# A hybrid decoder step: wx in four loads, vectors on SyncE's queue, later row loads, and reordered instruction queues

## The edit

The eight loads of wx become four (1, 1, 2 and 4 steps of 128 features) and the eight of the first x block five. The load of the vectors moves from ScalarE's queue to the head of SyncE's. The first four row loads wait for the last wx load instead of the second, and the row loads after them wait until the third pair of the second x block has landed. The orders of the calls on SyncE, TensorE, ScalarE and VectorE change. No arithmetic changes. The diff shows the loads and the first part of each engine's new order; the orders further on are permuted in the same way.

```diff
--- before.py
+++ after.py
@@ -55,10 +55,11 @@
 RING_S = 6
 XC = 4
 XH = 8
-HEAD_PARTS = tuple((i, i + 1) for i in range(8))
-HEAD_BUSY = 1
+WX_PARTS = ((0, 1), (1, 2), (2, 4), (4, 8))
+X0_PARTS = ((0, 1), (1, 2), (2, 4), (4, 6), (6, 8))
+HEAD_BUSY = 3
 PAIRS = ((0, 2), (2, 4), (4, 6), (6, 8))
-X_PARTS = (HEAD_PARTS, PAIRS, PAIRS)
+X_PARTS = (X0_PARTS, PAIRS, PAIRS)
 RING = 3
 OUT_PARTS = ((0, 8), (8, 15), (15, 22))
 
@@ -283,7 +284,7 @@
         raw_in = [sem(f"raw_in{i}") for i in range(2 * RING)]
         whi_ready = sem("whi_ready")
         w_ready = sem("w_ready")
-        wx_in = [sem(f"wx_in{i}") for i in range(len(HEAD_PARTS))]
+        wx_in = [sem(f"wx_in{i}") for i in range(len(WX_PARTS))]
         wxhi_ready = sem("wxhi_ready")
         wxlo_ready = sem("wxlo_ready")
         x_in = [[sem(f"x_in{b}_{i}") for i in range(len(parts))] for b, parts in enumerate(X_PARTS)]
@@ -432,6 +433,8 @@
 
         @block.sync
         def _(sp):
+            sp.dma_start(vec[:, :], vecs).then_inc(vec_in, 16)
+
             def load_unit(n):
                 k, before = ring_slot(n)
                 if before is not None and before < N_SPLIT:
@@ -464,9 +467,6 @@
             load_x(0, 2)
             load_x(0, 3)
             load_x(0, 4)
-            load_x(0, 5)
-            load_x(0, 6)
-            load_x(0, 7)
             load_x(1, 0)
             load_x(1, 1)
             load_x(1, 2)
@@ -476,12 +476,12 @@
             load_x(2, 1)
             load_x(2, 2)
             load_unit(0)
+            load_unit(1)
+            load_unit(2)
             load_last(1)
-            load_unit(1)
             load_last(2)
+            load_x(2, 3)
             load_last(3)
-            load_x(2, 3)
-            load_unit(2)
             load_unit(3)
             load_unit(4)
             load_unit(5)
@@ -544,6 +544,8 @@
                 n = P if m < SEQ // P else DT
                 if k == 0:
                     pool.wait_ge(wx_in[HEAD_BUSY], 16)
+                if k == BLK // P:
+                    pool.wait_ge(x_in[1][2], 16)
                 if k < BLK // P:
                     pool.dma_start(row0[:, k, :], x_tok[m * P:m * P + n, :]).then_inc(row0_in[k], 16)
                     return
@@ -582,9 +584,9 @@
             load_rows(12)
             load_rows(13)
             load_rows(14)
+            load_consts(0, 9)
             load_rows(15)
             load_rows(16)
-            load_consts(0, 9)
             load_residual()
             pool.wait_ge(in_read, U_V + 1)
@@ -759,6 +761,7 @@
 
             def smp_attend():
                 pe.wait_ge(smp_dve, 4)
+                pe.wait_ge(v_ready, 1)
                 for g in range(NKV):
                     d = slice(g * HEAD, (g + 1) * HEAD)
                     MM(M0[d, 256:256 + R], vc[:, d], pcT[:, g, :], start=True, stop=False, skip_group_check=True)
@@ -806,29 +809,29 @@
             x_step(1, 2)
             x_step(1, 3)
             gates(0)
+            along(1)
             x_step(1, 4)
-            along(1)
             gates(1)
             x_step(1, 5)
+            gates(2)
             x_step(1, 6)
-            gates(2)
             x_step(1, 7)
             gates(3)
             x_step(2, 0)
             x_step(2, 1)
             gates(4)
             x_step(2, 2)
+            along(3)
+            gates(5)
             x_step(2, 3)
-            gates(5)
+            gates(6)
             x_step(2, 4)
-            along(3)
-            gates(6)
             x_step(2, 5)
             x_step(2, 6)
+            x_step(2, 7)
...
@@ -938,8 +941,7 @@
         def _(act):
             A = nc.scalar.activation
             chain = Chain(act, act_chain)
-            act.dma_start(vec[:, :], vecs).then_inc(vec_in, 16)
-            for j, (lo, hi) in enumerate(HEAD_PARTS):
+            for j, (lo, hi) in enumerate(WX_PARTS):
                 c = slice(lo * BLK, hi * BLK)
                 act.dma_start(raw_a[:, c], wx[:, c]).then_inc(wx_in[j], 16)
@@ -1122,76 +1124,76 @@
             act.wait_ge(vec_in, 16)
 
             x_tile(0)
-            x_tile(1)
             split_wx(0)
-            x_tile(2)
             split_wx(1)
             split_wx(2)
+            x_tile(1)
+            x_tile(2)
             split_wx(3)
             x_tile(3)
-            lam_exp()
             split_wx(4)
             x_tile(4)
+            lam_exp()
             split_wx(5)
             x_tile(5)
+            x_tile(6)
             rows(0)
-            x_tile(6)
-            rows(1)
             split_wx(6)
             x_tile(7)
+            x_tile(8)
+            x_tile(9)
+            x_tile(10)
+            rows(1)
+            x_tile(11)
+            x_tile(12)
+            x_tile(13)
...
@@ -1594,140 +1596,140 @@
 
 
             dve.wait_ge(vec_in, 16)
+            split_wx(0)
+            split_wx(1)
             setup_1()
-            split_wx(0)
+            split_wx(2)
             x_tile(0)
+            split_wx(3)
             x_tile(1)
             x_tile(2)
-            split_wx(1)
-            split_wx(2)
-            split_wx(3)
             x_tile(3)
+            split_wx(4)
+            x_tile(4)
+            split_wx(5)
+            x_tile(5)
             setup_2()
-            x_tile(4)
-            split_wx(4)
-            x_tile(5)
-            split_wx(5)
-            split_wx(6)
             x_tile(6)
             x_tile(7)
+            split_wx(6)
+            x_tile(8)
             split_wx(7)
-            rstds(0)
-            x_tile(8)
-            z_block(0)
             x_tile(9)
-            tap(0)
             x_tile(10)
             x_tile(11)
+            x_tile(12)
+            rstds(0)
+            x_tile(13)
...
```

More of the change, by code:

```diff
@@ L820, in _ @@
             x_step(2, 2)
+            along(3)
+            gates(5)
             x_step(2, 3)
-            gates(5)
+            gates(6)
             x_step(2, 4)
-            along(3)
-            gates(6)
             x_step(2, 5)
             x_step(2, 6)
+            x_step(2, 7)
             along(2)
-            x_step(2, 7)
+            gates(7)
             x_step(3, 0)
-            gates(7)
             x_step(3, 1)
@@ L841, in _ @@
             x_step(4, 1)
+            gates(9)
             x_step(4, 2)
-            gates(9)
             x_step(4, 3)
@@ L861, in _ @@
             in_unit(4)
+            gates(16)
+            probs_T(0, 0)
             in_unit(5)
-            probs_T(0, 0)
             smp_scores()
-            gates(16)
+            gates(17)
             probs_T(0, 1)
             in_unit(6)
-            gates(17)
+            scores(2)
             probs_T(1, 0)
-            scores(2)
-            values_T()
-            probs_T(1, 1)
             gates(18)
             in_unit(7)
+            probs_T(1, 1)
             gates(19)
+            values_T()
             smp_probs_T()
@@ L880, in _ @@
             in_unit(8)
+            in_unit(9)
             probs_T(2, 0)
-            in_unit(9)
+            attend(1)
             probs_T(2, 1)
-            attend(1)
+            attend(2)
             probs_T(3, 0)
-            attend(2)
+            out_unit(0, 0, 2)
             probs_T(3, 1)
-            out_unit(0, 0, 2)
+            out_unit(2, 0, 2)
+            attend(3)
             out_unit(1, 0, 2)
-            attend(3)
-            out_unit(2, 0, 2)
             out_unit(3, 0, 2)
             out_unit(0, 2, 4)
-            out_unit(2, 2, 4)
+            out_unit(3, 2, 4)
             out_unit(1, 2, 4)
             out_unit(0, 4, 8)
+            out_unit(2, 2, 4)
             out_unit(1, 4, 8)
             out_unit(2, 4, 8)
-            out_unit(3, 2, 4)
             out_unit(3, 4, 8)
@@ L966, in split_wx @@
             def split_wx(kt):
-                part = [lo <= kt < hi for lo, hi in HEAD_PARTS].index(True)
+                part = [lo <= kt < hi for lo, hi in WX_PARTS].index(True)
                 act.wait_ge(wx_in[part], 16)
@@ L1157, in _ @@
             x_tile(16)
+            rows(6)
             x_tile(17)
-            rows(6)
             rows(7)
@@ L1162, in _ @@
             decay(0)
+            rows(8)
             x_tile(18)
-            rows(8)
             decay(1)
@@ L1167, in _ @@
             rows(9)
+            keep_along(1)
             x_tile(20)
+            decay(2)
             x_tile(21)
-            keep_along(1)
-            decay(2)
             rows(10)
@@ L1174, in _ @@
             rows(11)
+            rows(12)
             root(0)
-            rows(12)
             stds(2)
             decay(4)
+            keep_along(3)
             rows(13)
+            decay(5)
             rows(14)
             x_tile(22)
-            decay(5)
-            keep_along(3)
             x_tile(23)
+            decay(6)
+            x_tile(24)
+            x_tile(25)
             rows(15)
-            x_tile(24)
+            x_tile(26)
             rows(16)
             stds(3)
-            x_tile(25)
-            x_tile(26)
             x_tile(27)
```

(191 more changed lines are left out.)

19 lines of the change are left out of this document (6 added, 13 removed).

## The computation

```python
u = rmsnorm(x, g_mix)
z = u @ w_in + b_in                       # columns: q, k, v, xb (512), yb (512)
attn = sliding_window_attention(q, k, v, sinks)      # window 128
xc = causal_conv(xb, conv_w, conv_b)      # width 4
lru = rg_lru(xc, h0, w_a, b_a, w_i, b_i, lam)        # gates, then a scan over time
h = x + concat([attn, lru * gelu(yb)]) @ w_out + b_out
gate, up = split(rmsnorm(h, g_ffn) @ w_ffn_in)
y = rmsnorm(h + (silu(gate) * up) @ w_ffn_out, g_final)
```

## The kernel as it stood

| | before |
|---|---|
| time, median of 3 runs | 427.68 us (424.81 to 428.63) |
| the profiled execution's own time | 425.74 us |
| its span (slowest core) | 423.6 us |
| spans of the 8 cores | 419.0 to 423.6 us |
| TensorE busy | 402.2 us (95%) |
| VectorE busy | 311.7 us (74%) |
| ScalarE busy | 262.0 us (62%) |
| TensorE in the last of 40 slices of 10.6 us | 0 tenths |

### Profiler output for the unedited kernel

How to read it: one execution, slowest core, us unless ns; L and a number is a source line. 1 busy time by engine, 2 the same in 40 slices (tenths; PEclk the granted TensorE clock), 3 DMA queues, 4 the chain that set the end, 5 groups by cost and what they waited for, 6 DMA issues and landing times.

```text
span 423.6 us, 6920 instructions; the slowest of 8 cores (419.0 to 423.6 us)
## 1 busy us (share of the span) xinstructions
PE 402.2 (95%) x2674; PEld 354.2 (84%) x2674; DVE 311.7 (74%) x598; ACT 262.0 (62%) x451; POOL 21.2 (5%) x45
## 2 busy tenths in 40 slices
PE   8787999999999999998999999999999999999990
PEld 3666776777996886776999999999999999999990
DVE  2825968999999978789998777777777766555314
ACT  2537869999857789999777444544544545444301
POOL 0300100150000001000000000000000000000001
PEclk9999999999999999999999999999999999999997
DMA  7996599340003423229883665555455456552002
GB/s 173 320 278 184 190 278 343 134 140 0 2 1 86 119 95 117 69 91 272 268 233 123 201 198 196 165 188 186 173 191 193 160 160 226 180 183 96 2 0 101
DMA packets 20448, 66.85 MB, mean 158 GB/s; under 512 B 2668, under 2 KB 2828, under 8 KB 20416
## 3 DMA queue, kind: packets, MB, share of 16 engines
q1 hardware_dynamic: 15840, 53.52, 40.3%
q0 software_dynamic: 3280, 10.75, 7.9%
q10 hardware_dynamic: 1296, 2.15, 1.8%
HBM read 65.19 MB, written 1.34 MB: 157 GB/s over the span
## 4 chain that ended last, share of the span: by engine, by line
PE 65%; ACT 13%; DMA 11%; DVE 8%; issue 1%; DVEq 0%; ACTq 0%; POOL 0%; SPq 0%
PE bank L608 19%; PE bank L609 19%; PE bank L610 19%; DMA row<-in_x_tok 4%; PE bank L685 4%; PE bank L646 3%; DMA raw_b<-in_xh 2%; DMA xrow<-in_x_tok 2%; DMA raw_a<-in_wx 2%; ACT s_p L1070 2%; ACT s_p L1077 1%; DVE x_lo L1327 1%; DVE qq L1430 1%; ACT xrow L956 1%; ACT qq L1042 1%
## 5 line engine op out<-in xcount | busy, mean ns | idle before, releaser
L979 ACT ACTIVATE w_hi<-w_raw 128x1024 fp32r<-128x1024 f32 (+1 forms) x76 | 78.8, 1036 | 86.5 <-PE bank L610 86.5
L1320 DVE TENSOR_TENSOR w_lo<-w_raw,w_hi 128x1024 fp32r<-128x1024 f32 (+1 forms) x76 | 90.5, 1191 | 14.8 <-ACT w_hi L979 14.8
L608 PE MATMUL bank<-u_hi,w_hi 128*128 128x260 f32 x352 | 99.7, 283 | 0.4 <-DVE u_lo L1809 0.3
L609 PE MATMUL bank<-u_lo,w_hi 128*128 128x260 f32 x352 | 99.4, 282 | 0.0
L610 PE MATMUL bank<-u_hi,w_lo 128*128 128x260 f32 x352 | 99.3, 282 | 0.0
L608 PEld LDWEIGHTS bank<-u_hi,w_hi 128*128 128x128 f32 x352 | 66.2, 188 | 0.9 <-DVE u_lo L1809 0.8
L608 PE MATMUL bank<-x_hi,wx_hi 128*128 128x512 f32 (+2 forms) x160 | 60.3, 377 | 6.5 <-DVE x_lo L1327 4.9
L610 PEld LDWEIGHTS bank<-u_hi,w_lo 128*128 128x128 f32 x352 | 66.3, 188 | 0.0
L609 PEld LDWEIGHTS bank<-u_lo,w_hi 128*128 128x128 f32 x352 | 66.1, 188 | 0.0
L609 PE MATMUL bank<-x_lo,wx_hi 128*128 128x512 f32 (+2 forms) x160 | 55.8, 349 | 0.0
L610 PE MATMUL bank<-x_hi,wx_lo 128*128 128x512 f32 (+2 forms) x160 | 55.6, 348 | 0.0
(11 more groups left out here) (223 smaller groups left out, 666.7 us busy)
## 6 DMA issues: line engine op xcount, KB each, us to landing
w_raw<-in_units SPq DMA_DIRECT2D x70, 512.0 KB, 4.5
w_raw<-in_units SPq DMA_DIRECT2D x16, 448.0 KB, 4.0
xrow<-in_x_tok POOLq DMA_DIRECT2D x12, 512.0 KB, 6.2
xo<-in_xl SPq DMA_DIRECT2D x4, 516.0 KB, 17.4
raw_b<-in_xh SPq DMA_DIRECT2D x8, 256.0 KB, 10.5
raw_a<-in_wx ACTq DMA_DIRECT2D x8, 256.0 KB, 12.0
row<-in_x_tok POOLq DMA_DIRECT2D x4, 512.0 KB, 18.7
raw_a<-in_xh SPq DMA_DIRECT2D x4, 512.0 KB, 13.9
```

Of the source, the lines that this page charges most:

```text
L608: MM(out, wh, xh, start=first, stop=False)
L609: MM(out, wh, xl, start=False, stop=False)
L979: A(dst[:, 0:m], raw(n)[:, 0:m], ACT.Copy).then_inc(whi_ready, 1)
L1320: TT(dst[:, 0:m], raw(n)[:, 0:m], hi[:, 0:m], ALU.subtract).then_inc(w_ready, 1)
```

## On the chip

Run time went up by 0.61%.

The changed kernel took 429.61 us (median of 20 runs) against 426.91 us of the kernel before (median of 20): the ratio is 1.0061, with a 95% interval of 1.0047 to 1.0076. It is slower by 0.6%. The ratio leaves out the slow runs, one of the kernel before (445.92 us) and two of the changed kernel (448.74 and 470.83 us). In the profiled execution the cores' spans ran from 422.3 to 425.9 us (before: 419.0 to 423.6), its own time was 428.01 us, and TensorE was busy for 404.9 us of the slowest core's span.

The account below looks back on a forecast made before the run. TensorE was taken to bound the kernel. Minus 2.7, plus 2.0, minus about 1 ahead of the second block, minus about 1 from the shorter backlog: some 2.7 us off 427.7, so 425.0 us, range 420.5 to 429.0.

Parts of the forecast that it names:

- What bounds the kernel: Whole kernel: TensorE bounds it, busy for 402.2 of 423.6 us; what can be won lies in the head.
- The first matmul 2 us later: Head: x tile 0 split behind wx 0 to 2 and set-up; first matmul at 15.0 us instead of 12.95, plus 2.0 us.
- The 2.7 us stall: Head, first block: TensorE's longer x_lo wait, behind ScalarE's square of the second row tile, goes; minus 2.7 us.
- Minus 1 us ahead of the second block: Ahead of the second block: about 1 us goes of TensorE's 1.6 us wait for the first block's read-out.
- Minus 1 us from a shorter backlog: Second block's x split earlier, third block's x requested sooner, ScalarE's 2.9 us wait shrinks; at most 1 us.
- The strongest way to the slower side: Head: wx pair lands past 15 us, reordered queues hold TensorE some 3 us more; 433 us; slower by over 1%: 0.10.

## Review

### Why the prediction was wrong

The prediction was 425.0 us, 0.6% faster; measured were 429.6 us, 0.6% slower. The main cause is the order in which VectorE and ScalarE take their first calls. Each of TensorE's eight steps of a block needs one tile of x and one part of wx (both numbered from 0), split in two by ScalarE and VectorE. VectorE now splits x tile 0 behind its set-up (small operations on the loaded vectors, 3.1 us) and wx 2, and x tile 1 behind wx 3; ScalarE splits wx 3 behind x tile 2; and x tile 2 now lands with tile 3, at 15.2 us instead of 9.8 (medians of the cores, as are the next figures). So x tile 1 is split at 17.9 us instead of 13.4. The second step starts at 19.2 us instead of 15.6, and the second block at 41.3 instead of 38.1. With x tiles 0 and 1 split ahead of wx 2 and 3, and the loads left as changed, the second step came at 14.6 us and the ratio to the kernel before was 1.0028 (1.0007 to 1.0050) instead of 1.0061: about half of the loss. From the second block's second step to the end the changed kernel takes 380.1 us against 379.4, so some 0.7 us more is lost behind the head.

Step by step:

- **What bounds the kernel** was read rightly: TensorE. Nine profiled kernels reached the second block's second step between 41.0 and 46.4 us, and all took 379.4 to 381.8 us from there (medians of the cores).
- **The first matmul 2 us later** was right in mechanism (it stands behind the set-up and wx 2) and nearly in size: 12.7 to 14.3 us on the median core. The size is partly luck: wx 2 landed at 12.0 us, not at the assumed 13, but on four cores the set-up ended last, at 11.8 to 14.6 us. And it was not enough to price this step. With x tile 0 alone moved to the front the first matmul came at 10.9 us, TensorE then waited up to 5.0 us ahead of the second step, and the ratio stayed at 1.0066.
- **The step that failed: the sum stopped at the first matmul.** The queues were not followed one step on, to x tile 1. There the changed kernel is 3.6 us late (15.6 to 19.2 us), not 2.0. On four cores TensorE waits 0.6 to 2.2 us there for x tile 1; three others come to it late, and without a wait, since their first step ran in part at the lower clock.
- **The clock was left out.** In the changed kernel four of the eight cores ran part of their first two steps at 1.2 GHz, matmuls of 512 columns 0.43 us apart instead of 0.23, after TensorE had waited 3.5 to 4.1 us ahead of the first matmul, or 2.5 and then 2.2 us one step apart. On the slowest core some eight matmuls were slowed, 8 x 0.2 = 1.6 us. On the three cores that waited longest for the first matmul it was the first step that was slowed, and with it the start of the second. How much of the loss this makes is not settled: with 12 warm-up matmuls instead of 9, the lower clock was left on one core in the first block, and the ratio was 1.0054 (1.0030 to 1.0078).
- **The 2.7 us stall goes**: it did, but in that size it was the stall of one core. It arose because ScalarE took the square of a row tile, and the wait for that row, ahead of its split of wx 6. Before the change the time from the sixth to the eighth step was 0 to 3 us more than two steps of 2.78 us on the eight cores, 0.65 on the median of them; after it, nothing on any. The slowest core of one execution was taken for all.
- **Minus 1 us ahead of the second block**, for which no reason was given: nothing; VectorE's read-out of the first block made TensorE wait 1.6 us before and after.
- **Minus 1 us from a shorter backlog**: nothing. ScalarE's wait for the third block's x did go, but TensorE had work then in both kernels, and the stretch behind it got no shorter: 380.1 us against 379.4.
- **The strongest way to the slower side** named a landing of the wx pair past 15 us and queues that hold TensorE up by some 3 us more. The queues did hold it up, between 12 and 21 us of the run. But the wx pair landed at 12.0 us on the median core; the landing at 15.2 us that mattered was that of the pair of x tiles 2 and 3.

The new waits of the row loads (for the last part of wx and for the second block's x) are not the cause: with them taken back and all else as changed the kernel was no faster, at a ratio of 1.0090 (1.0058 to 1.0122), and the pair of x tiles 2 and 3 landed at 16.8 us instead of 15.2. The larger loads aren't the cause alone either: with eight single loads of each and the new order the ratio was 1.0082 (1.0051 to 1.0113), and on one core eight issues held ScalarE for 7.35 us instead of 1.85. The old orders with the new loads were not run as a whole, so the shares of order and loads are not separated in full.

What is left once x tiles 0 and 1 are early, some 0.3%, is not fully explained. In that run the lead of 4.6 us on the changed kernel at the second step shrank to 1.1 us at the second block: first at the third step, where TensorE waited up to 1.9 us for x tile 2 out of the larger load, then at the eighth, where it waited up to 2.1 us for wx 7, which ScalarE splits behind x tile 13. With wx 7 moved up as well, TensorE waited 0.9 to 2.7 us for the rows' reciprocal and ran the start of the second block at the lower clock, and the ratio was 1.0067. With the squares moved up as well it was 1.0048, and the rows landed late in that execution, at 33.5 us. None of these runs touched the later orders, and in all of them the stretch behind the head is longer than the 379.4 us of the kernel before, by 0.5 to 2.4 us. In the changed kernel TensorE waits 3.0 to 3.4 us between 140 and 205 us, mostly in the attention, instead of 2.2 to 2.4; that this is part of the rest is likely, but no run shows it. No order tried beat the kernel before.

### What to carry to other kernels

When the first calls of several in-order queues are permuted, follow each of the consumer's first steps back through every queue to the transfer that ends last, not just the first step: a call placed ahead of its need hands its own transfer's landing to everything behind it. A bound engine that is fed almost without a gap from some point on makes the rest nearly rigid: here the time to reach that point differed by 5.4 us over nine kernels, and the time behind it by 2.4. The same point in two traces then tells most of the result, but the stretch behind it should still be compared core by core, as it hid 0.7 us here. Read such a stretch on all cores, since a stall of the slowest core in one execution may be absent on the median one.

### What the hardware showed that was not expected

A wait of TensorE can cost more than its length. In the run with 12 warm-up matmuls one core had a single wait of 1.94 us behind a full first step, and its matmuls then fell from 0.23 to 0.43 us apart:

```profile
19.10 0.50 PE L610 MATMUL bank<-x_hi,wx_hi 128*128 128x512 f32 x1 [1.94 <-DVE x_lo L1329]
...
20.51 0.63 PE L611 MATMUL bank<-x_lo,wx_hi 128*128 128x512 f32 x1
20.93 0.63 PE L612 MATMUL bank<-x_hi,wx_lo 128*128 128x512 f32 x1
```

Waits of about the same length on other cores were followed by no slow matmul (2.0 and then 1.6 us on a core of the changed kernel). And the issue of loads is not free for an engine that also computes: four loads of wx took ScalarE 1.85 us to issue, eight of them 7.35 us on one core and 4.95 to 7.73 over the eight, for the same bytes.
